# A hybrid decoder layer on eight cores: order and waits of the first tile, the step to the second tile, the attention blocks, and a split last subtile

## The chip, the cores and the metric

The kernel runs on the 8 cores of one Trainium2 chip, one sequence of the batch on each, with no exchange between cores. The metric is the device time in microseconds of the slowest core; lower is better.

## The reference

x is (8, 4096, 1024) in float32. The layer computes

```python
xn = rms_norm(h, mix_norm[l])
proj = jnp.einsum("bsd,dp->bsp", xn, w_in[l]) + b_in[l]
q, k, v, cb, cc, cx, ga, gc = jnp.split(proj, splits, axis=-1)
attn = sliding_window_attention(q, k, v, sinks[l])        # window 128, 8 heads of 64, 2 kv heads
conv = cb * causal_depthwise_conv(cc * cx, conv_w[l])      # 3 taps
merged = (jax.nn.sigmoid(ga) * jnp.einsum("bsc,cd->bsd", attn, w_attn_branch[l])
          + jax.nn.sigmoid(gc) * jnp.einsum("bsc,cd->bsd", conv, w_conv_branch[l]))
h = h + jnp.einsum("bsd,de->bse", merged, w_out[l])
hn = rms_norm(h, ffn_norm[l])
up = causal_depthwise_conv(jnp.einsum("bsd,df->bsf", hn, w_up[l]), ffn_conv_w[l])
gate, val = jnp.split(up, 2, axis=-1)                      # 2816 each
h = h + jnp.einsum("bsf,fd->bsd", jax.nn.silu(gate) * val, w_down[l])
return rms_norm(h, final_norm)
```

## The kernel before

A core's 4096 tokens are 8 tiles of 512, and a tile is 4 subtiles (s) of 128 rows. A first loop over the tiles does the mixer and writes h and the normed rows to HBM; a second loop over the tiles does the ConvFFN. The weights are converted to bf16 by GpSimd's DMAs and stay in W; the mixer's are replaced by the FFN's during the last mixer tile. Each engine has a program of its own, and the engines meet by semaphores with waits written out by hand. `psum_order` gives each result in PSUM one of eight banks in turn, and `bank_free` makes TensorE wait until the result of eight uses before has been read.

TensorE, mixer, tile t: `warm` matmuls on zeros and, in tile 0, the transposes of the normed x (L456, 8 of 128x128 for a subtile); then the projections q0 to q3 and k (`project`, L374, eight matmuls of 512 columns each), v (L473), and the scores of the first query block (L386, pairs of matmuls on 64 rows). Then four times: cx, cc, cb (L374), PV (L405), and the scores of the next block. Tiles 0 and 7 transpose the attention rows on TensorE (L415), tiles 1 to 6 by DMA (SP, L1031). Then ga and gc, and the two branches (L505 reads attnT, L510 reads convT), and w_out (L423, 64 matmuls in 8 banks). In the FFN: up projections L533, down projections L436, a subtile in two halves of 512 columns with 22 matmuls each.

ScalarE: the sums of squares (L552), the scaling of x rows 2 and 3 of tile 0 (L567), the exponential of the sinks (L608, needs cst), q and k out of PSUM (L615, L620), exp of the scores (L588), cx (L629), the sigmoids (L645), Silu (L657). DVE: the scaling of x rows 0 and 1 of tile 0 (L762), the copies of the transposed x into nT (L769, one a subtile; they wait for cst, cbf and L608), the next tile's row scaling `x_rows` (L736), `h_rows` (L746), the mask (L726), cc*cx (L792) and the convolution (L799 to L810), the attention rows (L697 to L713), the gates (L820), w_out's adds (L756), and in the FFN the taps (L849), the down adds (L858) and the last scaling (L864). GpSimd: `root` (L890, L898: 1/sqrt of the mean square), the merge (L940), the products (L981), and the weight loads (L872). SP: all other loads and stores; the DMA transposes of x rows (L1027) into nT, and the stores of the output (L1063).

In tile 0 the order of GpSimd is root 0, root 1, loads 0 and 1, root 2, load 2, root 3, the rest of the loads. ScalarE issues the loads of cbf (identity and masks, needed by the transposes) and of all constants cst at the start; SP issues x rows 0 to 3. Once the last but one weight load has landed, SP loads G1 (the norm's weights by column) and tile 1's x rows. GpSimd computes the roots of tile 1 after its last merge, and DVE does `x_rows(1, s)` among w_out's adds of tile 0: s = 0 behind the adds of subtile 0, s = 1 behind those of subtile 1, and 2 and 3 ahead of those of subtile 3.

Behind the last down projection: DVE adds (L858), ScalarE squares the row of 1024 (L552), GpSimd takes the root, DVE scales (L864), SP stores 512 KB.

Of the kernel before, what the change touches and what calls it, by code (L numbers as in the profile page):

```python
# [12 lines left out]
D = 1024  # L13
# [47 lines left out]
MIX_LOADS = [(0, 1), (1, 1), (2, 2), (4, 2)] + [(i, 3) for i in range(6, 42, 3)] + [(42, 4), (46, 4)]  # L61
# [3 lines left out]
def psum_order(ntiles):  # L65
# [47 lines left out]
def build_nc(ntiles):  # L113
# [15 lines left out]
    with ExitStack() as ctx:  # L129
# [23 lines left out]
        rs = sb("rs", [128, 12], F32)  # L153
        sk = sb("sk", [128, 8], F32)
# [65 lines left out]
        silu_done = newsem("silu_done")  # L220

# [14 lines left out]
        dd_done = newsem("dd_done")  # L236
        fin_done = newsem("fin_done")
# [13 lines left out]
        cst_in = newsem("cst_in")  # L251
        g1_in = newsem("g1_in")
# [43 lines left out]

        ROW_COL = {"x": 0, "h": 4, "o": 8}
# [64 lines left out]
        def tensor_program(pe):  # L362
# [6 lines left out]
            def project(t, it):  # L369
                key = slot_use(t, it)  # L370
                ap = weights(t, it)
                bank_free(pe, key)
                for kc in range(8):
                    ins = pe.matmul(bank(key), ap[:, kc * 128:(kc + 1) * 128], nT[:, kc, :], start=kc == 0, stop=kc == 7)  # L374
                ins.then_inc(full(key)[0], 1)

            def scores(t, qb):
                for pc in ([1] if (t == 0 and qb == 0) else [0, 1]):
                    for kv in range(2):
                        key = ("sc", t, qb, pc, kv)  # L380
                        kcol = (qb + pc) * 128
# [3 lines left out]
                        bank_free(pe, key)  # L385
                        pe.matmul(bank(key), KT[kv * 64:(kv + 1) * 64, kcol:kcol + 128],  # L386
                                  QT[kv * 64:(kv + 1) * 64, :, qb * 128:(qb + 1) * 128],
                                  start=True, stop=True).then_inc(full(key)[0], 1)

            def pv(t, qb):  # L390
# [3 lines left out]
                pe.wait_ge(mk_done, gq + 1)  # L394
                pe.wait_ge(v_done, t + 1)
                if t > 0:
                    pe.wait_ge(kvh_done, 2 * t)
                for kv in range(2):
                    key = ("p%d" % kv, t, qb)
                    b = USE[key] % 8  # L400
                    bank_free(pe, key)
# [25 lines left out]

            def down(t, s, hh, js):
# [22 lines left out]
            for s in range(NSUB):  # L451
# [6 lines left out]
                warm((2, 2, 2, 5)[s])  # L458
            for t in range(ntiles):
                if t == 0:  # L460
                    pe.wait_ge(nT0_done, 4)
                else:
                    for s in range(NSUB):
                        pe.wait_ge(nT_in[s], 16 * t)
                for it in range(5):
                    project(t, it)
# [4 lines left out]
                for s in range(NSUB):  # L471
                    for kc in range(8):
# [4 lines left out]
                for c in range(4):  # L477
                    project(t, 6 + 3 * c)
# [3 lines left out]
                    project(t, 8 + 3 * c)  # L482
                    pv(t, c)
# [8 lines left out]
                for c in range(8):  # L492
# [5 lines left out]
                    if turned(t):  # L498
                        pe.wait_ge(at_done, n_at(t, 3))
                    else:  # L500
# [726 lines left out]
```

## Time and profile before

| | us |
|---|---|
| runs of the kernel, median of 3 | 1691.13 (1691.09 to 2029.57) |
| profiled execution | 1691.85 |
| its span on the slowest core (7) | 1690.3 |
| spans of the eight cores | 1683.5 to 1690.3 |
| from the span's start to the first projection | 23.64 |
| up to w_out of tile 0 | 103.35 |
| TensorE idle between tiles 0 and 1 | 3.58 |
| FFN of the eight tiles | 911.7 |
| behind the last matmul | 8.3 |

A span runs from the first to the last instruction of a core. The run of 2029.57 is one with a lower clock on a whole die; the other two agree to 0.1 us. An operation's duration in the rows is its own; for TensorE the ends are modelled, so the time of a group of matmuls is read from the start of the group to the start of the next. "idle before <- X" is how long the engine stood idle ahead of a row and what released it.

### The profile page before, as it was taken

To read this page: it belongs to the slowest core of one execution; us is meant where nothing else is said; L and a number is where in the kernel's file an instruction comes from. 1 tells how busy PE (TensorE), PEld (TensorE's weight loads), DVE (VectorE), ACT (ScalarE), POOL (GpSimd) and SP (SyncE) were. 2 spreads that over 40 slices of the span, in tenths; PEclk is the share of its full clock that TensorE was granted. 3 is DMA by queue.
4 is the path that set the end of the run, shared out by engine and by line. 5 is a ranking of instruction groups with operands and counts; after the bars stand their busy time and mean duration, and the time that the engine had idled before them with its cause. 6 is when DMAs were issued, how large, how long until landed. Compare 5 with 4: busy or idle time off the path is not lost.

```text
span 1690.3 us, 28908 instructions; the slowest of 8 cores (1683.5 to 1690.3 us)
## 1 busy us (share of the span) xinstructions
PE 1668.7 (99%) x8339; PEld 766.3 (45%) x8339; DVE 959.2 (57%) x1418; ACT 688.6 (41%) x1383; POOL 530.5 (31%) x903
## 2 busy tenths in 40 slices
PE   7999999999999999999999999999999999999998
PEld 3434444444444444444444444444444444444443
DVE  2545464545546564627738647557377385574672
ACT  3434343443434343425515425345155253352451
POOL 4130413131221303234414424234144143342440
PEclk8999999999999999999999999999999999999999
DMA  8983130404050322679921120120211201201201
GB/s 155 166 202 83 41 120 11 149 7 150 14 150 14 94 69 57 132 123 214 151 63 63 26 100 1 38 88 1 64 63 26 92 9 38 88 1 51 75 1 50
DMA packets 115178, 128.49 MB, mean 76 GB/s; under 512 B 79056, under 2 KB 79312, under 8 KB 115024
## 3 DMA queue, kind: packets, MB, share of 16 engines
q1 hardware_dynamic: 99120, 95.96, 18.1%
q0 software_dynamic: 15616, 30.41, 11.4%
q8 instruction: 72, 1.18, 0.3%
q14 instruction: 82, 0.67, 0.1%
q10 hardware_dynamic: 288, 0.26, 0.1%
HBM read 96.21 MB, written 41.94 MB: 82 GB/s over the span
## 4 chain that ended last, share of the span: by engine, by line
PE 97%; DVE 1%; DMA 1%; issue 1%; POOL 0%; ACT 0%; SPq 0%; DVEq 0%; POOLq 0%; ACTq 0%
PE ps L533 36%; PE ps L374 27%; PE ps L436 18%; PE ps L423 6%; PE ps L505 3%; PE ps L510 3%; PE ps L386 1%; PE ps L405 1%; PE ps L473 1%; DMA s_X<-x 1%; DMA s_nT<-s_xsb 0%; DVE s_tmp L804 0%; DVE s_nT L769 0%; PE ps L415 0%; POOL s_W L872 0%
## 5 line engine op out<-in xcount | busy, mean ns | idle before, releaser
L533 PE MATMUL ps<-s_hnT,s_W 128*128 128x512 bf16 x2816 | 609.1, 379 | 0.0
L849 DVE SCALAR_TENSOR_TENSOR s_tmp<-ps,s_cst,s_tmp 128x511 f32<-128x511 f32 x704 | 478.3, 742 | 117.4 <-POOL s_tmp L989 102.1
L374 PE MATMUL ps<-s_nT,s_W 128*128 128x512 bf16 x2112 | 478.9, 382 | 5.9 <-DMA s_nT<-s_xsb 3.6
L533 PEld LDWEIGHTS ps<-s_hnT,s_W 128*128 128x128 bf16 x2816 | 275.5, 98 | 332.3
L670 ACT ACTIVATE s_tmp<-ps,s_cst 128x512 f32<-128x512 f32 x352 | 241.1, 687 | 223.8 <-PE ps L533 216.7
L374 PEld LDWEIGHTS ps<-s_nT,s_W 128*128 128x128 bf16 x2112 | 202.6, 98 | 258.5 <-issue 28.7
L981 POOL TENSOR_TENSOR s_actT<-s_tmp,s_tmp 128x512 bf16<-128x512 f32 x176 | 224.3, 1275 | 126.4 <-ACT s_tmp L657 126.1
L820 DVE TENSOR_TENSOR s_tmp<-ps,s_tmp 128x512 f32<-128x512 f32 x128 | 88.3, 691 | 193.0 <-PE ps L505 182.4
L940 POOL TENSOR_TENSOR s_mergedT<-s_tmp,s_tmp 128x512 bf16<-128x512 f32 x64 | 102.9, 1608 | 219.0 <-DVE s_tmp L820 219.0
L645 ACT ACTIVATE s_tmp<-ps,s_cst 128x512 f32<-128x512 f32 x128 | 87.0, 687 | 182.8 <-PE ps L374 182.7
L552 ACT ACTIVATE s_tmp<-s_X 128x1024 bf16<-128x1024 f32 x32 | 33.8, 1057 | 252.5 <-DVE s_X L858 252.5
L890 POOL TENSOR_SCALAR s_va<-s_ss 128x1 f32<-128x1 f32 x96 | 23.4, 244 | 352.0 <-ACT s_tmp L552 256.6
L858 DVE TENSOR_TENSOR s_X<-ps,s_X 128x512 f32<-128x512 f32 x64 | 43.9, 692 | 144.1 <-PE ps L436 143.0
L657 ACT ACTIVATE s_tmp<-s_tmp 128x512 f32<-128x512 f32 x176 | 110.6, 628 | 28.4 <-DVE s_tmp L849 28.4
L989 POOL TENSOR_TENSOR s_tmp<-s_tmp,s_fx 128x2 f32<-128x2 f32 x308 | 59.6, 195 | 193.1 <-ACT s_tmp L670 191.3
L423 PE MATMUL ps<-s_W,s_mergedT 128*128 128x512 bf16 x512 | 111.8, 379 | 0.0
L552 ACT ACTIVATE s_PT<-s_X 128x1024 bf16<-128x1024 f32 x60 | 63.1, 1052 | 96.1 <-DVE s_X L756 96.0
L588 ACT ACTIVATE s_PT<-ps 128x512 bf16<-128x512 f32 x126 | 65.1, 602 | 75.1 <-PE ps L386 75.0
L436 PE MATMUL ps<-s_W,s_actT 128*128 128x512 bf16 x384 | 93.3, 379 | 0.0
L864 DVE SCALAR_TENSOR_TENSOR s_X<-s_X,s_rs,s_G 128x1024 f32<-128x1024 f32 x32 | 41.1, 1285 | 87.2 <-POOL s_rs L898 87.2
L930 POOL COPY s_cxh<-s_CX 128x2 f32<-128x2 f32 x32 | 6.4, 201 | 233.1 <-DVE s_CX L792 233.1
L436 PE MATMUL ps<-s_WDq,s_actT 128*128 128x512 bf16 x320 | 79.5, 379 | 0.0
(83 smaller groups left out, 1287.2 us busy)
## 6 DMA issues: line engine op xcount, KB each, us to landing
s_X<-x SPq DMA_DIRECT2D x32, 512.0 KB, 6.0
h<-s_X SPq DMA_DIRECT2D x32, 512.0 KB, 3.1
s_X<-h SPq DMA_DIRECT2D x32, 512.0 KB, 5.7
out<-s_X SPq DMA_DIRECT2D x32, 512.0 KB, 2.6
s_W<-wst POOLq DMA_DIRECT2D x24, 512.0 KB, 13.0
s_W<-wst POOLq DMA_DIRECT2D x12, 768.0 KB, 36.7
hn<-s_xsb SPq DMA_DIRECT2D x32, 256.0 KB, 3.1
s_W<-wres POOLq DMA_DIRECT2D x2, 1024.0 KB, 68.7
```

Source lines behind the costliest of these rows:

```text
L374: ins = pe.matmul(bank(key), ap[:, kc * 128:(kc + 1) * 128], nT[:, kc, :], start=kc == 0, stop=kc == 7)
L423: ins = pe.matmul(bank(key), mergedT[:, kc, s * 128:(s + 1) * 128], W[:, NI_MIX + kc, hh * 512:(hh + 1) * 512], start=kc == 0, stop=kc == 7)
L436: ins = pe.matmul(bank(key), actT[:, j, s * 128:(s + 1) * 128], ap[:, hh * 512:(hh + 1) * 512], start=j == 0, stop=j == 21)
L533: ins = pe.matmul(bank(key), W[:, m, kc * 128:(kc + 1) * 128], hnT[:, kc, :], start=kc == 0, stop=kc == 7)
L552: act.activation(out=junk, in_=src, func=AF.Square, scale=1.0 / 32.0, accum_out=ss[:, col:col + 1]).then_inc(sq_done, 1)
L645: act.activation(out=tmp[(2 * c + i) % 6][:], in_=bank(key), func=AF.Sigmoid, bias=cc(C_BIAS + ITEMS[18 + 3 * c + i][2]), scale=1.0).then_ ...
L657: act.activation(out=tmp[2 * j % 6][:], in_=tmp[2 * j % 6][:], func=AF.Silu).then_inc(silu_done, 1)
L670: act.activation(out=tmp[m % 6][:], in_=bank(key), func=AF.Identity, scale=cc(C_FW + m * 3 + 2)).then_inc(fa_done, 1)
L820: dve.tensor_tensor(out=x[:], in0=bank((kind, t, c)), in1=x[:], op=ALU.mult).then_inc(gm_done, 1)
L849: dve.scalar_tensor_tensor(out=a[:, lo:T], in0=bank(("up", t, m))[:, 0:T - lo], scalar=cc(C_FW + m * 3 + kk), in1=a[:, lo:T], op0=ALU.mult ...
L940: pool.tensor_tensor(out=mergedT[:, c, :], in0=tmp[2 * c % 6][:], in1=tmp[(2 * c + 1) % 6][:], op=ALU.add).then_inc(mg_done, 1)
L981: pool.tensor_tensor(out=actT[:, j, :], in0=tmp[2 * j % 6][:], in1=tmp[(2 * j + 1) % 6][:], op=ALU.mult).then_inc(act_done, 1)
```

## The change

It has these parts. (1) Constants: ScalarE's queue loads only the 8 columns GM at the start (`gm_in`); SP loads x0, x1, cbf, x2, x3, then the rest of cst. (2) Weights: the first four loads are of one item each, and GpSimd's order is root 0, loads 0 to 2, root 1, loads 3 and 4, root 2, load 5, root 3, the rest. (3) DVE copies the transposed x subtile by subtile as `x0_turned`, which waits for GM only, the first two right behind the scaling of rows 0 and 1. (4) TensorE's order in tile 0: transposes 0, warm 2, transposes 1, warm 3, then the first half (256 rows) of q0, transposes 2, first half of q1, transposes 3, first halves of q2 and q3, and, when all of nT is there, the four second halves. (5) `scores` and `pv` have no waits of their own between matmuls; `scores_ready` and `pv_ready` wait ahead, for scores and CX before PV (for the first block before the last subtile of v). The branches' waits for attnT and convT stand at c = 0 alone. (6) Tile 1's four `x_rows` stand ahead of all w_out adds of tile 0, and SP loads G1 between x rows 2 and 3 of tile 1. (7) The last subtile's second down half is two quarters of 256 columns in banks of their own; squares are summed in three parts (`ssl`), G1 is multiplied in ahead of the root, the last scaling is shared by ScalarE (columns 0 to 511, with a store of its own) and DVE.

The diff, without declarations and repeated context:

```diff
-MIX_LOADS = [(0, 1), (1, 1), (2, 2), (4, 2)] + [(i, 3) for i in range(6, 42, 3)] + [(42, 4), (46, 4)]
+MIX_LOADS = [(0, 1), (1, 1), (2, 1), (3, 1), (4, 2)] + [(i, 3) for i in range(6, 42, 3)] + [(42, 4), (46, 4)]
...
+    order.append(("dd", ntiles - 1, 3, 2))
...
+            def scores_ready(t, qb):
+
+                if qb == 0:
+                    pe.wait_ge(qk_done, 5 * t + 5)
+                    if t > 0:
+                        pe.wait_ge(kvh_done, 2 * t - 1)
+                for pc in ([1] if (t == 0 and qb == 0) else [0, 1]):
+                    for kv in range(2):
+                        bank_free(pe, ("sc", t, qb, pc, kv))
+                bank_free(pe, ("cx", t, qb))
...
-                        pe.wait_ge(qk_done, 5 * t + 5)
-                        if t > 0:
-                            pe.wait_ge(kvh_done, 2 * t - 1)
-                        bank_free(pe, key)
...
+            def pv_ready(t, qb):
+                pe.wait_ge(mk_done, 4 * t + qb + 1)
+                if qb == 0:
+                    pe.wait_ge(v_done, t + 1)
+                    if t > 0:
+                        pe.wait_ge(kvh_done, 2 * t)
+                for kv in range(2):
+                    bank_free(pe, ("p%d" % kv, t, qb))
...
+            def down_last(q):
+
+                key = ("dd", L, 3, 1 + q)
+                bank_free(pe, key)
+                for j in range(22):
+                    ap, n = w_down(j)
+                    ins = pe.matmul(bank(key)[:, 0:256], actT[:, j, 384:512], ap[:, 512 + q * 256:768 + q * 256],
+                                    start=j == 0, stop=j == 21)
+                ins.then_inc(full(key)[0], 1)
...
+            turn_x0(0)
+            warm(2)
+            turn_x0(1)
+            warm(3)
+            pe.wait_ge(nT0_done, 2)
+            project_half(0, 0)
+            turn_x0(2)
+            project_half(1, 0)
+            turn_x0(3)
+            project_half(2, 0)
+            project_half(3, 0)
+            pe.wait_ge(nT0_done, 4)
+            for g in range(4):
+                project_half(g, 1)
...
+                    if s == 3:
+                        scores_ready(t, 0)
...
-                    project(t, 6 + 3 * c)
+                    project(t, 6 + 3 * c, ready=True)
...
+                    pv_ready(t, c)
+                    if c < 3:
+                        scores_ready(t, c + 1)
...
+            def square_last():
+
+                k = out_slot(L, 3)[0]
+                for i, (lo, hi) in enumerate(LAST_PARTS):
+                    act.wait_ge(dd_done, 8 * L + 6 + i + 1)
+                    act.wait_ge(sq_done, n_row("o", L, 1 if i == 0 else 2) + max(i - 1, 0))
+                    if i == 0:
+                        act.wait_ge(rs_done, n_row("o", L - 1, 3))
+                    act.activation(out=tmp[5 - i % 2][:].bitcast(BF16)[:, 0:hi - lo], in_=X[:, k, lo:hi], func=AF.Square,
+                                   scale=1.0 / 32.0, accum_out=ssl[:, i:i + 1]).then_inc(sq_done, 1)
+                act.wait_ge(rs_done, n_row("o", L, 3))
+                act.wait_ge(gx_done, 3)
+                act.activation(out=X[:, k, 0:512], in_=tmp[0][:], func=AF.Copy, scale=rs[:, 11:12]).then_inc(la_done, 1)
+                act.wait_ge(la_done, 1)
+                act.dma_start(out=out_d[S_TOK - 128:S_TOK, 0:512], in_=X[:, k, 0:512]).then_inc(la_out, 16)
+                act.wait_ge(la_out, 16)
...
+            for s in range(NSUB):
+                if s < 2:
+                    dve.wait_ge(rs_done, n_row("x", 0, s))
+                    dve.wait_ge(x_in[s], 16)
+                    dve.tensor_scalar(out=xsb[s][:], in0=X[:, s, :], scalar1=rs[:, s:s + 1], scalar2=0.0,
+                                      op0=ALU.mult, op1=ALU.add).then_inc(x0v_done, 1)
+                else:
+                    x0_turned(s - 2)
+            x0_turned(2)
+            x0_turned(3)
...
                 if t == 0:
                     dve.wait_ge(g1_in, 16)
+                    for s in range(NSUB):
+                        x_rows(1, s)
                 for s in range(NSUB):
-                    if t == 0 and s == 3:
-                        x_rows(1, 2)
-                        x_rows(1, 3)
                     wout(t, s)
-                    if t == 0 and s < 2:
-                        x_rows(1, s)
...
             root("x", 0, 0)
-            root("x", 0, 1)
             load_mixer(0)
             load_mixer(1)
+            load_mixer(2)
+            root("x", 0, 1)
+            load_mixer(3)
+            load_mixer(4)
             root("x", 0, 2)
-            load_mixer(2)
+            load_mixer(5)
             root("x", 0, 3)
```

## Rows read from the trace of the kernel before

**Rows 1.** Page, head and part 1: engines' busy us, share of span, instructions
```profile
span 1690.3 us, 28908 instructions; the slowest of 8 cores (1683.5 to 1690.3 us)
...
PE 1668.7 (99%) x8339; PEld 766.3 (45%) x8339; DVE 959.2 (57%) x1418; ACT 688.6 (41%) x1383; POOL 530.5 (31%) x903
```

**Rows 2.** Timeline, 0 to 40 us: start, us, engine, line, operation, [idle before]
```profile
8.32 0.55 POOL L898 TENSOR_TENSOR s_rs<-s_va,s_mhalf 128x1 f32<-128x1 f32 x1
...
13.15 0.75 DVE L762 TENSOR_SCALAR s_xsb<-s_X,s_rs 128x1024 bf16<-128x1024 f32 x1 [3.34 <-POOL s_rs L898]
...
14.05 1.01 PE L456 MATMUL ps<-s_cbf,s_xsb 128*128 128x128 bf16 x8 [2.94 <-DVE s_xsb L762]
...
18.76 4.62 DVE L769 TENSOR_TENSOR s_nT<-ps,s_cst 128x1024 bf16<-128x1024 bf16 x4 [4.86 <-ACT s_sk L608]
...
23.64 10.48 PE L374 MATMUL ps<-s_nT,s_W 128*128 128x512 bf16 x40 [2.03 <-DVE s_nT L769]
...
33.96 1.95 PE L473 MATMUL ps<-s_W,s_nT 128*128 128x128 bf16 x32
```

**Rows 3.** Half a us: PE, PEld, DVE, ACT, POOL busy; PEclk, DMA share, GB/s
```profile
20.50:21.00 0.50, 0.50 (x2) 0.18 (x1) 0.50 (x1) 0.00 (x0) 0.50 (x1) 0.59 0.88 86
```

**Rows 4.** Page, part 6: queue, count, KB each, median us to landing
```profile
s_W<-wst POOLq DMA_DIRECT2D x2, 256.0 KB, 5.6
...
s_AC<-s_arow SPq DMA_TRANSPOSE x24, 2.5
```

**Rows 5.** Line L872, window of the last mixer weight load
```profile
L872 POOL DMA_DIRECT2D s_W<-wres x1: 747/747/747, 28.0 to 28.0; - x1
...
DMA to landing us min/median/max: 72.6/72.6/72.6
```

**Rows 6.** Timelines between tiles 0 and 1, and the start of tile 3
```profile
103.35 13.98 PE L423 MATMUL ps<-s_W,s_mergedT 128*128 128x512 bf16 x64
...
108.37 1.53 POOL L898 TENSOR_TENSOR s_rs<-s_va,s_mhalf 128x1 f32<-128x1 f32 x1 [0.21 <-POOL s_va L890]
...
114.73 2.47 DVE L736 SCALAR_TENSOR_TENSOR s_xsb<-s_X,s_rs,s_G 128x1024 bf16<-128x1024 f32 x2
...
120.91 11.65 PE L374 MATMUL ps<-s_nT,s_W 128*128 128x512 bf16 x40 [3.58 <-DMA s_nT<-s_xsb]
132.40 1.95 PE L473 MATMUL ps<-s_W,s_nT 128*128 128x128 bf16 x32
...
308.20 8.80 PE L374 MATMUL ps<-s_nT,s_W 128*128 128x512 bf16 x40
```

**Rows 7.** Line L1027, 116 to 119 us: tile 1's last two DMA transposes
```profile
L1027 SPq DMA_TRANSPOSE s_nT<-s_xsb x2: 1217/1224/1230, 116.1 to 117.5; - x2
...
DMA to landing us min/median/max: 3.1/3.1/3.1
```

**Rows 8.** Timelines of the attention blocks, tiles 0, 1, 3 and 7
```profile
48.29 0.61 PE L386 MATMUL ps<-s_QT,s_KT 64*128 64x512 bf16 x4
...
134.28 0.92 PE L386 MATMUL ps<-s_QT,s_KT 64*128 64x512 bf16 x4
...
348.53 0.76 DVE L713 TENSOR_TENSOR s_arow<-ps,s_rcp 128x256 bf16<-128x256 f32 x2 [0.17 <-DVE s_rcp L702]
...
352.05 1.02 PE L505 MATMUL ps<-s_AC,s_W 128*128 128x512 bf16 x4
...
707.81 0.75 PE L386 MATMUL ps<-s_QT,s_KT 64*128 64x512 bf16 x4
```

**Rows 9.** Timeline behind the last matmul
```profile
1682.08 0.69 DVE L858 TENSOR_TENSOR s_X<-ps,s_X 128x512 f32<-128x512 f32 x1 [4.06 <-PE ps L436]
1683.03 1.06 ACT L552 ACTIVATE s_tmp<-s_X 128x1024 bf16<-128x1024 f32 x1 [8.35 <-DVE s_X L858]
...
1685.80 1.28 DVE L864 SCALAR_TENSOR_TENSOR s_X<-s_X,s_rs,s_G 128x1024 f32<-128x1024 f32 x1 [3.04 <-POOL s_rs L898]
```

**Rows 10.** Page, part 5: group L657: busy, mean ns of one, idle before
```profile
L657 ACT ACTIVATE s_tmp<-s_tmp 128x512 f32<-128x512 f32 x176 | 110.6, 628 | 28.4 <-DVE s_tmp L849 28.4
```

More of the change, by code:

```diff
@@ L457, in tensor_program, with project_half @@
                 ins.then_inc(full(key)[0], 1)
-                warm((2, 2, 2, 5)[s])
+            def project_half(g, half):
+                key = ("q", 0, g)
+                ap = weights(0, g)
+                lo = half * 256
+                for kc in range(8):
+                    ins = pe.matmul(bank(key)[:, lo:lo + 256], ap[:, kc * 128:(kc + 1) * 128], nT[:, kc, lo:lo + 256],
+                                    start=kc == 0, stop=kc == 7)
+                if half == 1:
+                    ins.then_inc(full(key)[0], 1)
+            turn_x0(0)
[12 more added lines that the diff above has]
+                project_half(g, 1)
             for t in range(ntiles):
-                if t == 0:
-                    pe.wait_ge(nT0_done, 4)
-                else:
+                if t > 0:
                     for s in range(NSUB):
                         pe.wait_ge(nT_in[s], 16 * t)
-                for it in range(5):
+                for it in range(4 if t == 0 else 0, 5):
                     project(t, it)
@@ L542, in tensor_program @@
                     for hh in range(2):
-                        down(t, s, hh, range(22))
+                        if t == L and s == 3 and hh == 1:
+                            down_last(0)
+                            down_last(1)
+                        else:
+                            down(t, s, hh, range(22))
         def scalar_program(act):
@@ L854, in vector_program @@
                     dve.wait_ge(h_in[k], 16 * (turn + 1))
+                    if t == L and s == 3:
+                        rows_last()
+                        break
                     for hh in range(2):
@@ L1004, in gpsimd_program @@
                 for s in range(NSUB):
-                    root("o", t, s)
+                    if t == L and s == 3:
+                        root_last()
+                    else:
+                        root("o", t, s)
         def sync_program(sp):
@@ L1062, in store_out @@
                 r0 = t * T + s * 128
-                sp.dma_start(out=out_d[r0:r0 + 128, :], in_=X[:, k, :]).then_inc(o_out[k], 16)
-            for s in range(NSUB):
-                load_x(0, s)
+                lo = 512 if t == L and s == 3 else 0
+                sp.dma_start(out=out_d[r0:r0 + 128, lo:D], in_=X[:, k, lo:D]).then_inc(o_out[k], 16)
+            load_x(0, 0)
+            load_x(0, 1)
+            sp.dma_start(out=cbf[:], in_=cbf_d).then_inc(cbf_in, 16)
+            load_x(0, 2)
+            load_x(0, 3)
+            sp.dma_start(out=cst[:, 0:C_GM], in_=cst_d[:, 0:C_GM]).then_inc(cst_in, 16)
             for t in range(ntiles):
@@ L1077, in sync_program @@
                     for s in range(NSUB):
+                        if t == 0 and s == 3:
+                            sp.dma_start(out=G1[:], in_=cst_d[:, C_G1:C_G1 + D]).then_inc(g1_in, 16)
                         load_x(t + 1, s)
```

85 lines of the change are left out of this document (59 added, 26 removed).

## The prediction

> **What bounds the kernel now.** I read the views in this order. The page's busy row: TensorE is busy for 1668.7 of 1690.3 us [rows 1]. An edit elsewhere is worth only what it takes out of TensorE's 21.6 idle us, out of matmuls at the low clock, or out of waits between matmuls. The page's head: the slowest core sets the time, the quickest needs 1683.5 [rows 1]; this is core 7, whose rows I read. The timeline of the start: the first projection begins at 23.64, 40 matmuls and V follow [rows 2]. Between tiles 0 and 1 TensorE has its one large gap, 3.58 us, ended by a DMA transpose [rows 6]. Then the attention blocks [rows 8], and the tail behind the last matmul [rows 9]. Up and down projections, over half of the span, aren't touched, but for the last of them.
>
> The sum is made against the profiled execution: 1691.85 us, span 1690.3. The median of the runs, 1691.13, is 0.7 below it.
>
> **Part 1, the start.** Before: DVE's copies into nT start at 18.76, after 4.86 idle for ScalarE's L608, thus for all of cst and for ScalarE's scaling of rows 2 and 3. Four copies take 4.62, 1.15 each; TensorE then projects q0 to q3 and k, up to the V group at 33.96 [rows 2]. At the high clock eight matmuls of 512 columns take 1.73 (40 of them 8.63: 8.80 less the modelled overlap at the end [rows 6]), so k began at 32.23.
>
> After, on core 7: x rows 0 and 1 come as before; cbf and cst leave their way, for which I count 0.3. xsb1 was scaled by 13.15 + 0.75 = 13.9 [rows 2], now 13.6. Its transposes take 1.0 at the low clock, to 14.75. DVE's copies of subtiles 0 and 1 end at 13.65 + 2 x 1.15 = 16.0, and `warm(3)` fills TensorE until then (3 x 512 columns at 1.2 GHz, 1.28). From 16.1 TensorE has work without a gap. A half is 8 x 256 columns: 1.7 us at the low clock, 0.87 at the high one. Its order: half 0, transposes 2, half 1, transposes 3, halves 2 and 3, second halves. The clock decides. Before, it rose within 20.50 to 21.00 in a stretch of transposes and warm-ups, was lost again behind the 2 us gap ahead of 23.64 (the 40 matmuls take 10.32 to V's start, 1.69 over 8.63) [rows 2, 3]. After, TensorE is busy from 13.75 on, so I let it rise by 20.8: half 0 to 17.8, transposes 2 to 18.8, half 1 to 20.5, transposes 3 to 21.3, halves 2 and 3 to 23.1, 32 second halves of 0.109 to 26.6. DVE's last copy is there at 22.5. Gain 32.23 - 26.6 = 5.6. Were the clock up at 17.4, k would begin at 25.0, gain 7.2; were it up only behind the first halves, 28.4, gain 3.8. Cores differ in this, so I take **6.0**.
>
> The cover of this is the weights. The first load took 5.6 to land, issued behind root 1 [rows 4]; now it is issued behind root 0, at 8.32 + 0.55 = 8.9 [rows 2], and even with 7 us in x's traffic it is there by 16. GpSimd issues five loads around root 1 and one more between roots 2 and 3, as before; roots 2 and 3 are due only for turns at 17.8 and 20.5. The stream of loads is as long as before and starts 4 us earlier with more queued, so its last one, landed at 28.0 + 72.6 = 100.6 [rows 5], moves to about 95.5. It is needed by w_out, which started at 117.33 - 13.98 = 103.35 and moves to 97: still hidden by 1.5. Without that cover each us it is late costs one. The constants on SP (cst behind all of x) are needed first by ScalarE's q0, after 22: nothing.
>
> **Part 2, tile 0 to tile 1.** Before: DVE's last two row scalings of tile 1 (L736) wait behind w_out's adds, to 114.73 + 2.47 = 117.2; the last transpose is issued at 117.5 and lands 3.1 later [rows 6, 7]. TensorE, done at 117.33, goes on at 120.91 at the low clock: 40 matmuls until V at 132.40, 11.49 us where tile 3's take 8.63. After, all four scalings stand ahead of the adds. GpSimd's roots for tile 1 are done by 108.37 + 1.53 = 109.9 [rows 6]; the first is used at 106.9, four scalings of 1.28 end at 112.0; SP's four transposes, each 1.22 to issue, go out by 112.1, and the last lands at 115.2, 2.1 us before 117.33. The x load of subtile 3 stands behind G1's now but was the last of the four anyway, and the loads, released by a weight load, come about 5 us earlier while TensorE comes 6 earlier: of the 2.1 that leaves 1. DVE's adds of w_out start 5 us later; w_out has eight banks, and q0 of tile 1 needs the first only at 117.33. Gain 3.58 + 0.2 for the gap's edges, and 11.49 - 8.63 = 2.86 for the clock: **6.6** on core 7 (less on cores that didn't lose the clock, but they aren't last). Bounds: 0 if the wait stays as long as it was, 6.6 if it goes.
>
> **Part 3, waits around scores, PV and branches.** A scores block is busy for 0.61 in tile 0, with two waits a matmul, and from 0.92 (the first) to 0.75 (the last) in the 28 blocks of tiles 1 to 7, with three; their mean is 0.87 [rows 8]. With no wait between the matmuls I expect 0.55, so on paper 28 x 0.3 = 8.4 us. I take nearly none of it. In tile 3 DVE ends the last attention row at 348.53 + 0.76 = 349.29; its DMA transpose takes 2.5 [rows 4], to 351.9 with SP's step, and TensorE needs it for L505 at 352.05. From the first mask on DVE's chain has only its own latencies in it. So TensorE would arrive early and wait. Over the six tiles with DMA transposes the distance is 0.15 to 0.45 (one stands in the rows); tiles 0 and 7, with TensorE's transposes, already wait for the same chain. Sum: 3 x 0.1 + 3 x 0.4, less 0.05 a tile for the waits that now stand inside V: 1.5 - 0.4, taken as **1.0**, between 0 and 2. The waits that the branches lose are on semaphores reached long before: nothing. The wait for the CX bank stands ahead of PV now; it may hold TensorE by 0.1, inside the slack just named.
>
> **Part 4, the tail.** Before: the last matmul ends at 1682.0, then add 0.69, square 1.06, root, scaling 1.28 up to 1687.08, store [rows 9]. After, 256 columns are left for the last piece. The add: 0.38 to 0.42 (L713's two of 128x256 take 0.76 [rows 8]), -0.27. The square: 1.06 for 1024 elements and 0.63 for 512 [rows 9, 10] put 256 at 0.4, -0.65. The scaling is split, DVE's half beside ScalarE's, which at 0.63 is the longer, -0.6. GpSimd's add takes the place of its scale. The stores move the same bytes by two queues: 0. TensorE issues 44 matmuls of 256 columns for 22 of 512: +0.06. **1.5**, between 1.0 and 1.9.
>
> Sum: 6.0 + 6.6 + 1.0 + 1.5 = 15.1. The span falls from 1690.3 to 1675.2, the profiled run from 1691.85 to 1676.8, the median from 1691.1 to **1676.0**.
>
> **Rivals.**
> (a) The clock stays low through the new start, since transposes and half-width matmuls don't raise it. All at half speed: 21.5 (behind transposes 3) + 3.4 + 6.8 = 31.7, gain 0.5; raised in between, 3.8. For it: the four transposes of before fell into a stretch that rose only near 21 [rows 3]. Against: it rose. Time 1678 to 1681.5, middle 1680. Beside this stands a rule of the Trainium skill ("TensorE: Matmul & The Clock Gate", Part 4: PE-mode transpose): TensorE's transposes don't count as busy for the clock gate. By that rule the first term would be 0.5 to 3.8; the trace leaves it open, since warm-ups stood between the transposes.
> (b) The waits come off in full because DVE's chain moves with TensorE. Part 3 is 8.4, time 1668.6. Against: L505 stands 0.15 behind the landing.
> (c) The gap before tile 1 stays, x rows or a transpose being late. Part 2 gives 0 to 2, time 1680.6 to 1682.6.
> (d) Weights are late in tile 0, since x, constants and weights share the engines; 3 to 5 us of part 1 go back. Time 1679 to 1681.
> (e) Slower: PV's new wait for DVE's CX operation (3 a tile, 24 in all) closes a loop, and TensorE follows DVE. It decides from 15.1/24 = 0.63 us a block; at 0.8 the time is 1676 + 19 = 1695. Against: DVE reads PV's result only behind four more operations of the convolution, so a late PV doesn't hold the chain.
>
> **How the numbers follow.** Forecast 0.55; (a) 0.17; (b) 0.06; (c) 0.08; (d) 0.12; (e) 0.02. The bounds of parts 1, 3 and 4 put the forecast's own case at 1672 to 1680. With (a), (c) and (d), 8 in 10 are held by **1671 to 1682**; (b), (e) and the end of (c) are outside. 2% is 33.8 us, about what a measurement of this kernel can tell from no change. All best bounds together give 7.2 + 6.6 + 8.4 + 1.9 = 24, and (e) needs 2 us a block to lose it: faster 0.01, same 0.98, slower 0.01.
>
> **What would show it.** k near 26 (32.2 before) and the granted clock at the high level from 21 on; no idle time ahead of tile 1's L374, and its 40 matmuls in 8.6; scores blocks near 0.5 and, new, some tenths of idle time ahead of L505 in tiles 1 to 6, released by the transpose; 6.8 from the last matmul to the end (8.3 before); less spread over the cores. It is wrong if k starts after 29, if tile 1 waits again, or if tiles 1 to 6 are each a us shorter with no idle time ahead of L505.

## The result, and the profile after

| | before | after |
|---|---|---|
| runs, median | 1690.59 (6 runs, from 1689.84) | 1681.27 (6 runs, from 1680.73) |
| median without the highest ones | 1690.08 (5 runs) | 1681.02 (5 runs) |
| ratio, without them | | 0.9946 [0.9931, 0.996] |
| profiled execution | 1691.85 | 1681.02 |
| its span, slowest core | 1690.3 (core 7) | 1679.5 (core 0) |
| spans of the eight cores | 1683.5 to 1690.3 | 1676.8 to 1679.5 |

The median fell by 9.3 us, the profiled execution by 10.8, where 15.1 was forecast. (The highest runs, 2029.57 before, 1771.8 and one more of 2018.86 after, are ones with a lower clock on a whole die, and neither the ratios nor the medians of the experiments below hold any.) Here the span is cut at five starts that both kernels have, on the core that is the slowest after (0) and on the one that was before (7). V is the group that projects v.

| stretch, us | core 0 before | after | gained | core 7 before | after | gained |
|---|---|---|---|---|---|---|
| start to V of tile 0 (Part 1) | 33.64 | 27.58 | 6.06 | 33.96 | 26.74 | 7.22 |
| V of tile 0 to w_out | 69.38 | 69.28 | 0.10 | 69.39 | 69.50 | -0.11 |
| w_out to tile 1's first projection (Part 2) | 17.71 | 14.13 | 3.58 | 17.56 | 13.90 | 3.66 |
| this projection to V of tile 1 (Part 2) | 11.45 | 8.63 | 2.82 | 11.49 | 8.63 | 2.86 |
| V of tile 1 to the first up projection (Part 3) | 637.64 | 641.30 | -3.66 | 637.73 | 641.10 | -3.37 |
| the rest: FFN and tail (Part 4) | 920.18 | 918.58 | 1.60 | 920.17 | 918.53 | 1.64 |

The stretches of Parts 1, 2 and 4 came out near their terms, and the one from V to w_out, which has no term, stayed as it was. The stretch of Part 3, seven mixer tiles, was to be 1.0 us shorter and is 3.4 to 3.7 longer.

The page of after, its head and part 1 (columns as in [rows 1]):

```profile
span 1679.5 us, 28623 instructions; the slowest of 8 cores (1676.8 to 1679.5 us)
...
PE 1659.6 (99%) x8387; PEld 766.0 (46%) x8387; DVE 960.4 (57%) x1422; ACT 689.6 (41%) x1388; POOL 531.9 (32%) x906
```

TensorE is still busy for all but 19.9 us: 10.8 us of span are gone, 9.1 of them as busy time. By stretches (core 7 before, core 0 after) 3.1 of the 9.1 are in the start, which also has six warm-ups fewer, and 2.9 in tile 1's first 40 matmuls, at the high clock now. The last 3.2 are in the seven tiles, and they are no gain: busy time fell there from 637.4 to 634.2, but idle time rose from 0.4 to 7.1. Waits that stood between single matmuls counted as busy time, and gathered they show as idle time.

The timeline of the start on core 0 (columns as in [rows 2]):

```profile
12.08 0.61 PE L486 MATMUL ps<-s_cbf,s_xsb 128*128 128x128 bf16 x8 [1.41 <-DVE s_xsb L873]
...
15.08 1.87 PE L495 MATMUL ps<-s_nT,s_W 128*128 128x256 bf16 x8 [1.63 <-DMA s_W<-wst]
...
25.86 1.89 PE L382 MATMUL ps<-s_nT,s_W 128*128 128x512 bf16 x8
```

L486 are transposes (here subtile 1's), L495 halves, L382 is k. The first half (15.08) is one us earlier than forecast, though it waits 1.63 for weights: the x rows came earlier still. k starts at 25.86, where 26.2 was forecast.

The same stretch by the us, core 0 and then core 7 (columns as in [rows 3]):

```profile
14.00:15.00 1.00, 0.00 (x0) 0.00 (x0) 0.19 (x1) 1.00 (x3) 0.42 (x2) 0.63 1.07 184
...
20.00:21.00 1.00, 1.00 (x8) 0.75 (x6) 0.53 (x1) 0.00 (x0) 1.00 (x2) 0.50 1.20 182
21.00:22.00 1.00, 1.00 (x11) 0.90 (x9) 0.69 (x1) 0.00 (x0) 1.00 (x2) 0.95 1.01 131
```

```profile
16.00:17.00 1.00, 0.90 (x6) 0.70 (x7) 0.00 (x0) 0.60 (x1) 1.00 (x2) 0.59 0.94 158
17.00:18.00 1.00, 0.91 (x13) 0.70 (x10) 0.00 (x0) 0.65 (x2) 1.00 (x3) 1.00 1.13 141
```

The third number from the end is PEclk. On core 0 the clock fell within 14 to 15, in the wait for weights, and is back at the high level at 21, as forecast (20.8). On core 7 it is back just before 17: hence the 7.22 instead of 6.06. The prediction had worked this case out as well: with the clock up at 17.4, k at 25.0 and a gain of 7.2, and on core 7 k starts at 25.02.

Between tiles 0 and 1, core 0 (answers to [rows 6]); the second fence is line L1157, tile 1's four DMA transposes (answers to [rows 7]):

```profile
96.86 13.98 PE L442 MATMUL ps<-s_W,s_mergedT 128*128 128x512 bf16 x64
...
104.51 1.45 POOL L1007 TENSOR_TENSOR s_rs<-s_va,s_mhalf 128x1 f32<-128x1 f32 x1 [0.21 <-POOL s_va L999]
106.19 1.28 DVE L820 SCALAR_TENSOR_TENSOR s_xsb<-s_X,s_rs,s_G 128x1024 bf16<-128x1024 f32 x1 [0.65 <-POOL s_rs L1007]
...
110.99 8.79 PE L382 MATMUL ps<-s_nT,s_W 128*128 128x512 bf16 x40
```

```profile
L1157 SPq DMA_TRANSPOSE s_nT<-s_xsb x4: 1231/1240/1342, 102.6 to 107.6; - x4
...
DMA to landing us min/median/max: 3.1/3.2/3.4
```

The gap of 3.58 is gone: the last transpose, issued at 107.6, lands about 3.2 later, at 110.8, while w_out ends at 110.8. The forecast had 1 us to spare there, the chip has none: w_out to tile 1's first projection takes 13.81 where nothing is late, and up to 14.42 on the eight cores.

Where TensorE waits in the whole kernel, core 0 (us in total, times, longest):

```profile
PE ps L424 <- DVE s_CX L901: 3.0, 7, 0.5
PE ps L528 <- issue: 2.2, 7, 0.4
```

Both rows are new, and each comes seven times: once in each of tiles 1 to 7. L528 is V: 24 of its matmuls, then 0.3 to 0.4 idle, then 8.

The tail's chain, from the last matmuls on (start, us, what), answers to [rows 9]:

```profile
1668.01 4.82 PE ps L453 x44
...
1672.92 0.44 DVE s_X L839
...
1675.30 0.72 ACT s_X L673
```

6.67 from the last matmul (1672.83) to the end, 8.33 before.

### The profile page after: what moved, and what is told of

It reads as the page before. It is cut to its first block, busy times and chain, and to the rows that moved or that the text cites. A ratio compares the mean times of both kernels' runs of the same rounds, so it can differ in the third digit from the quotient of the medians.

```text
span 1679.5 us, 28623 instructions; the slowest of 8 cores (1676.8 to 1679.5 us)
## 1 busy us (share of the span) xinstructions
PE 1659.6 (99%) x8387; PEld 766.0 (46%) x8387; DVE 960.4 (57%) x1422; ACT 689.6 (41%) x1388; POOL 531.9 (32%) x906
## 4 chain that ended last, share of the span: by engine, by line
PE 95%; DVE 2%; issue 1%; DMA 1%; ACT 1%; DVEq 0%; POOL 0%; POOLq 0%; ACTq 0%
PE ps L592 36%; PE ps L382 24%; PE ps L465 18%; PE ps L442 7%; PE ps L563 3%; PE ps L569 3%; PE ps L528 1%; PE ps L401 1%; PE ps L424 1%; DVE s_tmp L913 1%; PE ps L495 1%; DMA s_W<-wst 0%; DVE s_CX L901 0%; ACT s_PT L651 0%; PE ps L453 0%
## 5 line engine op out<-in xcount | busy, mean ns | idle before, releaser
L382 PE MATMUL ps<-s_nT,s_W 128*128 128x512 bf16 x2080 | 469.3, 379 | 1.6 <-DVE s_AC L919 0.8
L382 PEld LDWEIGHTS ps<-s_nT,s_W 128*128 128x128 bf16 x2080 | 198.3, 98 | 253.9 <-issue 25.3
```

## What happened in the seven tiles

Tile 2 in both kernels, the same stretch: end of V, first scores, first mask, first PV. Before, core 7:

```profile
224.64 1.95 PE L473 MATMUL ps<-s_W,s_nT 128*128 128x128 bf16 x32
226.52 0.90 PE L386 MATMUL ps<-s_QT,s_KT 64*128 64x512 bf16 x4
...
230.50 1.23 DVE L726 TENSOR_TENSOR s_PT<-s_PT,s_cbf 128x2048 bf16<-128x2048 bf16 x1 [3.05 <-ACT s_PT L588]
...
232.54 0.65 PE L405 MATMUL ps<-s_Vt,s_PT 128*128 128x65 bf16 x16
...
237.05 1.22 DVE L726 TENSOR_TENSOR s_PT<-s_PT,s_cbf 128x2048 bf16<-128x2048 bf16 x1
...
239.32 0.65 PE L405 MATMUL ps<-s_Vt,s_PT 128*128 128x65 bf16 x16
```

After, core 0:

```profile
212.24 1.50 PE L528 MATMUL ps<-s_W,s_nT 128*128 128x128 bf16 x24
214.12 0.61 PE L528 MATMUL ps<-s_W,s_nT 128*128 128x128 bf16 x8 [0.38 <-issue]
214.66 0.61 PE L401 MATMUL ps<-s_QT,s_KT 64*128 64x512 bf16 x4
...
218.64 1.23 DVE L810 TENSOR_TENSOR s_PT<-s_PT,s_cbf 128x2048 bf16<-128x2048 bf16 x1 [3.05 <-ACT s_PT L651]
...
221.02 0.64 PE L424 MATMUL ps<-s_Vt,s_PT 128*128 128x65 bf16 x16 [0.47 <-DVE s_CX L901]
...
221.30 1.61 DVE L913 SCALAR_TENSOR_TENSOR s_tmp<-s_CX,s_cst,s_tmp 128x512 f32<-128x512 f32 x2
...
225.19 1.22 DVE L810 TENSOR_TENSOR s_PT<-s_PT,s_cbf 128x2048 bf16<-128x2048 bf16 x1
...
227.43 0.65 PE L424 MATMUL ps<-s_Vt,s_PT 128*128 128x65 bf16 x16
```

From the first scores to the first mask both take 3.98, and from mask to mask both take 6.55: DVE's chain has the same length, and between the two masks of after DVE stands idle only for its own results, 0.17 to 0.18 at a time. What changed is its anchor. V to scores was 1.88 and is 2.42 here, since `scores_ready(t, 0)`, seven waits in all, now stands ahead of V's last subtile and holds matmuls that could run. Its first wait, for q and k out of PSUM, is met only at 213.25 (ScalarE's last copy of k), so late that the rest is paid in the open. Counted from V the first mask stands at V + 5.86 before and at V + 6.40 after: 0.54 later. This tile is among the worst: over tiles 1 to 7 of all cores V to scores takes 2.33 to 2.42, 0.47 more than before in the mean, and 7 x 0.47 is 3.3 us. In return the scores' own waits are gone (0.54 from start to start instead of 0.83), but TensorE then runs into DVE's pace and spends the gain on the 0.47 ahead of the first PV and in longer projections: from the end of a scores block to the next PV it takes 5.30 and 5.42 in the next two blocks of this tile, 5.19 before. I call this theory T: DVE's chain, hung on the first scores, paces these tiles. Its rival R: PV's new wait for the CX bank paces them (rival (e) in small).

## The experiments

Three chips did the runs, each with runs of the kernel before beside them. On the second and third the cores of one die took 930 to 934 us in the last stretch (918.6 to 926.6 on the other die, 918.6 on the first chip), at a granted clock near 0.99 over the span, in the kernel before as well. So runs of different chips are compared by their ratio to before, and stretches by the median over the cores. The ratios' intervals are about 0.0013 to each side, 2 us: totals that differ by less are told apart by the stretches, if at all. Edits are made to the changed kernel, and where it is said to another edit of it.

| kernel | chip | us | before beside it | ratio | tile 0: V to w_out | w_out to tile 1 | tiles 1 to 7 |
|---|---|---|---|---|---|---|---|
| changed kernel (first result) | | 1681.02 | 1690.08 | 0.9946 | 69.32 | 14.05 | 641.20 |
| e1_late_scores_wait | 1 | 1680.42 | 1691.24 | 0.9934 [0.992, 0.9948] | 70.58 | 14.83 | 637.92 |
| e2_cx_wait_back | 1 | 1683.48 | 1691.24 | 0.9954 [0.9941, 0.9966] | 70.63 | 14.23 | 640.38 |
| e3_both | 1 | 1682.28 | 1691.24 | 0.9940 [0.9928, 0.9952] | 70.68 | 14.28 | 637.93 |
| e4_old_waits | 1 | 1681.39 | 1691.24 | 0.9942 [0.993, 0.9953] | 71.05 | 14.32 | 638.11 |
| a0_changed_again | 2 | 1693.64 | 1702.51 | 0.9947 [0.9934, 0.996] | 69.75 | 14.34 | 641.24 |
| e7_no_halves | 2 | 1695.35 | 1702.51 | 0.9958 [0.9944, 0.9972] | 69.23 | 14.41 | 641.13 |
| e8_x_rows_back | 2 | 1699.47 | 1702.51 | 0.9982 [0.9972, 0.9993] | 69.63 | 17.56 | 641.19 |
| e10_late_wout_split | 2 | 1690.60 | 1702.51 | 0.9930 [0.9918, 0.9943] | 69.16 | 14.43 | 637.95 |
| e5_late_one_tap_less | 3 | 1687.13 (one run) | 1705.21 | | 69.19 | 14.29 | 632.69 |
| e6_old_one_tap_less | 3 | 1690.05 (one run) | 1705.21 | | 69.78 | 14.26 | 635.75 |
| e9_loads_back | 3 | 1698.34 | 1705.21 | 0.9961 [0.9948, 0.9974] | 70.10 | 14.05 | 641.25 |
| e11_split_x_early | 3 | 1693.38 | 1705.21 | 0.9933 [0.992, 0.9946] | 69.16 | 14.69 | 637.93 |

**The wait inside V.** e1 moves it behind V:

```diff
                 for s in range(NSUB):
-                    if s == 3:
-                        scores_ready(t, 0)
...
+                scores_ready(t, 0)
```

> The changed kernel with one edit: the waits for the first scores block of a tile stand behind V's last subtile, not ahead of it. Theory T (the anchor): DVE's chain from the first mask to the last attention row, 6.53 us a block, paces TensorE; it starts with the first scores, and these came 0.53 us later behind V's start (2.42 rather than 1.89), since seven waits behind k's evacuation hold V's last subtile. So the first scores come back to V + 1.9, each of tiles 1 to 7 is 0.5 shorter, about 3.5 us in all: 1677.8 where the changed kernel has 1681.3. Theory R (the wait for the CX bank ahead of PV, seven stalls of 0.42 to 0.47 listed as PV waiting for DVE's CX operation): the stalls stay and the time is within 1 us of the changed kernel's, 1680.5 to 1681.5.

The seven tiles take 637.92, 3.3 less, on every core. Tile 3 of e1 on core 5:

```profile
303.19 1.95 PE L526 MATMUL ps<-s_W,s_nT 128*128 128x128 bf16 x32
305.07 0.61 PE L401 MATMUL ps<-s_QT,s_KT 64*128 64x512 bf16 x4
...
311.39 0.65 PE L424 MATMUL ps<-s_Vt,s_PT 128*128 128x65 bf16 x16 [0.42 <-DVE s_CX L900]
...
317.84 0.65 PE L424 MATMUL ps<-s_Vt,s_PT 128*128 128x65 bf16 x16
```

V to scores is 1.88 again. The idle time ahead of the first PV stays (0.42), and yet the whole 3.3 us are won back: R has nothing left to explain. The total followed in part only: 1680.4 where 1677.8 was expected, and a ratio of 0.9934 against 0.9946, about 2 us, with intervals that overlap. The rest went into waits in tile 0 (below).

**PV's wait for CX.** e2 takes `bank_free(pe, ("cx", t, qb))` out of `scores_ready` and lets `project` wait for that bank, as before; e3 does this and e1's edit.

> The changed kernel with one edit: the wait for the CX bank stands ahead of the CX projection again, behind PV and scores. T: PV starts 0.45 earlier in each first block, but the next block's CC projection then waits that much longer for the bank that DVE's convolution frees; nothing gained, 1681.3 within 0.7. R: PV's stall is gone and each of seven tiles is 0.45 shorter, about 3 us: 1678.

> Both edits of the two kernels before it in one. T: as the late scores wait alone, 1677.8 within 0.7, since TensorE stays paced by DVE. R: as the CX wait alone, 1678. If both are right in part, it is below either, near 1675.

e2 gives 640.38, 0.8 less than the changed kernel; e3 gives 637.93, the same as e1. The same places in tile 2, core 0, of e2, and the first PV of this tile in e3:

```profile
213.67 1.50 PE L527 MATMUL ps<-s_W,s_nT 128*128 128x128 bf16 x24
215.35 0.61 PE L527 MATMUL ps<-s_W,s_nT 128*128 128x128 bf16 x8 [0.18 <-issue]
215.89 0.61 PE L400 MATMUL ps<-s_QT,s_KT 64*128 64x512 bf16 x4
```

```profile
220.51 0.64 PE L423 MATMUL ps<-s_Vt,s_PT 128*128 128x65 bf16 x16 [0.31 <-issue]
```

The 0.8 us of e2 are V's: `scores_ready(t, 0)` has one wait less there, six instead of seven, and V to scores takes 2.22 to 2.25 instead of 2.33 to 2.42. That is 0.12 a tile in the mean, 0.87 in seven tiles. So one more wait gathered at this place costs about 0.12 us, and T explains e2 too. The wait for CX was also not what most of the idle time ahead of PV is: with it gone, this falls from 0.42 to 0.31 (medians of e1 and e3), and the other waits gathered there stay. The 0.11 are lost again one block later: from first scores to first PV and from there to the second PV e1 takes 6.31 + 6.45, e3 6.20 + 6.57. R falls. The totals of e2 and e3, 1683.5 and 1682.3, lie above what T had said (1681.3 and 1677.8), by the same waits in tile 0.

**All waits as before.** e4 puts back the waits of `scores`, `pv` and the branches, and keeps the other parts of the change.

> The changed kernel with all waits of scores, PV and branches as they were before the change: this weighs that part of the change. From the traces of before and after (core 0: V of tile 1 to the up projections takes 637.64 before and 641.30 after) the old waits are worth 3.7 us: T expects 1677.7, with scores blocks near 0.8 again, V + 1.9 for the first scores, and 35.2 from V to the first branch matmul. If the part were worth the 1.0 that the prediction gave it, it would be 1682.3; if the waits saved in full (8.4), 1689.

638.11, so part (5) of the change costs 3.1 us in this kernel, and in e1's form it gains 0.2. The kernel before takes 637.71 (median); what makes the 0.4 between it and e4 no run shows. The total of e4, 1681.4 for an expected 1677.7, has the waits in tile 0 as well. In one tile of e4 (core 5, tile 3) stands the wait that Part 3 of the prediction named, ahead of the first branch:

```profile
340.49 1.02 PE L558 MATMUL ps<-s_AC,s_W 128*128 128x512 bf16 x4 [0.18 <-DMA s_AC<-s_arow]
```

It is there in single tiles, and isn't what makes e1 and e4 equal in sum.

**Does DVE pace?** Under T the old waits, spread among the matmuls, should cost time as soon as DVE is quicker. e5 is e1, and e6 is e4, each with one of the four operations of the convolution cut to 2 of its 512 columns; the convolution is wrong by that tap. It is one of the two in the line 221.30 above, and the pair then takes 1.07 instead of 1.61.

```diff
-  dve.scalar_tensor_tensor(out=a[:], in0=cx[:, k:k + T], ...
+  w = T if k == 1 else 2
+  dve.scalar_tensor_tensor(out=a[:, 0:w], in0=cx[:, k:k + w], ...
```

> The kernel with the late scores wait, with the second tap of the mixer's convolution done on 2 columns rather than 512 (so that tap is left out of the rest): DVE's chain loses 0.65 of its 6.53 us a block and nothing else changes. To be read together with the kernel after it: the stretch from tile 1's V to the first up projection. T says DVE's chain paces TensorE in both kernels' parents (637.9 with the late waits, 638.1 with the old waits, where the waits cost the same). With DVE out of the way TensorE's own work decides: here 1.89 + 0.54 + 5.19 + 3 x (0.58 + 0.53 + 5.19) + 0.49 + 6.9 = 33.9 from V to the first branch matmul, 34.3 with the first block's wait for CX, where it is 35.1 now; 7 tiles make 632 to 633. If the waits' cost were hidden elsewhere, for instance in TensorE's sequencer, it stays at 637 to 638.

> The changed kernel with all waits of scores, PV and branches as before the change, and the same tap left out as in the kernel before it. T: scores blocks of 0.80 now bound TensorE: 35.0 from V to the first branch matmul rather than 35.2, so 636 to 637 for the seven tiles, 4 more than with the late waits. That difference is what the waits between matmuls are worth once DVE doesn't pace; at DVE's full work it is 0.2. The other theory (sequencer): both kernels equal within 0.5.

632.69 and 635.75: DVE's lighter block shortens e1 by 5.2 us and e4 by 2.4, and with it the same edit of the waits is worth 3.1 us, where it is worth 0.2 without. (One run each, but the eight cores of a run lie within 632.6 to 632.9 and 635.6 to 636.4.) The 3.1 is less than the 4 expected. Blocks of tile 3 on core 5, e5 first, then e6:

```profile
309.82 5.35 PE L382 MATMUL ps<-s_nT,s_W 128*128 128x512 bf16 x24
315.01 0.65 PE L424 MATMUL ps<-s_Vt,s_PT 128*128 128x65 bf16 x16
315.59 0.61 PE L401 MATMUL ps<-s_QT,s_KT 64*128 64x512 bf16 x4
...
321.32 0.65 PE L424 MATMUL ps<-s_Vt,s_PT 128*128 128x65 bf16 x16
```

```profile
317.76 0.65 PE L424 MATMUL ps<-s_Vt,s_PT 128*128 128x65 bf16 x16
318.33 0.85 PE L405 MATMUL ps<-s_QT,s_KT 64*128 64x512 bf16 x4
...
324.31 0.65 PE L424 MATMUL ps<-s_Vt,s_PT 128*128 128x65 bf16 x16
```

TensorE alone needs 6.31 us a block without waits between matmuls (315.01 to 321.32) and 6.55 with them (317.76 to 324.31); over all tiles and cores the three steps from PV to PV take 6.31 each in e5 and 6.66, 6.54 and 6.48 in e6 (medians). DVE's full chain needs 6.53 to 6.55. e5 gives part of its lead back ahead of the first PV: from the first scores to it 6.31, where e6 takes 6.02. The old waits filled TensorE's block up to about DVE's pace: taking them away uncovers DVE, and next to nothing is won.

**The halves.** e7 projects q0 to q3 whole once nT is complete, with warm-ups of 2 and 5 between the transposes instead.

> The changed kernel without halves: the transposes of subtiles 2 and 3 are followed by 2 and 5 warm-ups, and q0 to q3 are projected in full when all of nT is there. From the trace of the changed kernel: the last transposes would end 1.9 + 1.9 earlier at best but wait for their rows at 16.5 and 17.7; DVE's last copy would be ready near 19.5 to 20, four full projections take 6.9 at the high clock and up to 10 with part of them at the low one. So V of tile 0 begins 1.5 to 4 us later than with halves (27.6 on core 0, median 26.2), 28 to 30, if the first weights are there; the median is 1683 to 1685. If the halves bring nothing because weights or the clock set V's start, it stays within 1 of the changed kernel's beside it.

V of tile 0 starts at 28.30 (median) against 25.88 beside it, and the total is 1.7 us longer; 0.5 comes back behind V, as the last weight load is no longer late for w_out (69.23 against 69.75). The intervals of the totals overlap, so the 2.4 us at V are the firmer number: of Part 1's 6 us the halves are about 2. I put the rest down to the copies freed of cst and of ScalarE's L608, the earlier transposes and the earlier weight loads; only for the last is there a run (e9). The start of e7 on core 6:

```profile
15.17 1.01 PE L486 MATMUL ps<-s_cbf,s_xsb 128*128 128x128 bf16 x8 [1.08 <-ACT s_xsb L628]
16.11 1.06 PE L474 MATMUL ps<-s_PT,s_ones 128*64 128x512 bf16 x2
17.11 1.03 PE L486 MATMUL ps<-s_cbf,s_xsb 128*128 128x128 bf16 x8
18.07 1.29 PE L474 MATMUL ps<-s_PT,s_ones 128*64 128x512 bf16 x5
...
19.95 8.58 PE L382 MATMUL ps<-s_nT,s_W 128*128 128x512 bf16 x39 [0.59 <-DVE s_nT L853]
```

All 40 matmuls run at the high level here (8.63 from the first to V, and 8.91 on core 7; one of the 40 has no record, so if it is the first, the gap is nearer 0.4 than 0.59). The granted clock came up within 18 to 19 (0.50 before, 0.93 in it, 1.00 behind it), behind a stretch of transposes and warm-ups without a gap. Before, on core 7, it had been coming up by 21 as well and was lost again behind the gap of 2.03 [rows 2, 3]. Halves aren't needed to keep the clock; they are worth the time that they fill.

**x_rows.** e8 puts tile 1's row scalings back among w_out's adds.

> The changed kernel with tile 1's row scalings back among w_out's adds (0 behind subtile 0, 1 behind 1, 2 and 3 ahead of 3). As before the change: w_out to tile 1's q0 takes 17.6 rather than 14.1, and on cores that lose the clock in the gap the 40 matmuls take 11.5 rather than 8.6. So 3.5 on every core, 6.4 on the worst; slowest core 1681.3 + 6 = 1687. If the time stays within 2, the order of the scalings isn't what closed the gap.

The gap is back, though x and the roots come earlier than before:

```profile
112.87 8.79 PE L382 MATMUL ps<-s_nT,s_W 128*128 128x512 bf16 x39 [3.65 <-DMA s_nT<-s_xsb]
```

5.8 us longer than the changed kernel beside it, and Part 2 said 6.6. 3.2 of them are the gap; behind it one more part is the clock, which fell on some cores (the 40 matmuls take 8.63 to 11.42).

**The weights.** e9 issues the first weight loads behind the roots again.

> The changed kernel with GpSimd's first weight loads back behind root 1 (loads 0 to 2), root 2 (3, 4) and root 3 (5). Each load is issued 3 to 4 us later. If the first weights set the end of the first half (TensorE waits 0.8 to 2.3 us for them now), V of tile 0 comes 3 us later (26.2 to 29) and the last load is later too, by 2 to 3, in front of w_out: in all 3 to 6 us more than the changed kernel, ratio to before 0.9965 to 0.998. If the early loads only take bandwidth from the x rows, the x rows land earlier now, and the time is within 1 us of the changed kernel's (ratio 0.9947).

0.9961, where the changed kernel has 0.9946 and 0.9947: about 2.4 us, below the 3 to 6 expected and with overlapping intervals. The stretches agree: V starts at 27.77 (median) instead of 25.88 in a0, and V to w_out takes 70.10 instead of 69.75. On core 0 the first half then starts at 16.32, and a second wait follows:

```profile
16.32 1.86 PE L495 MATMUL ps<-s_nT,s_W 128*128 128x256 bf16 x8 [3.44 <-DMA s_W<-wst]
...
22.50 4.53 PE L495 MATMUL ps<-s_nT,s_W 128*128 128x256 bf16 x40 [0.50 <-DMA s_W<-wst]
```

In e1 to e4 the other end of the stream of loads was late. w_out of tile 0 needs the last load, and TensorE stood idle ahead of it for 0.3 to 2.8 us in e1, and for nothing on two cores up to 3.6 on another in e2; the table has it as 70.6 and more from V to w_out, 69.2 to 69.3 where nothing is late. e4, with the old waits, has it too, so it isn't the edit of the waits. Nor is it that chip alone: the changed kernel again (a0, second chip) waits 0.4 to 1.3 for that load on four cores, in its first result only one core did (0.5). The changed kernel wasn't run on the first chip, so what makes it 0.5 in one run and 3.6 in another stays open. e1 on core 6:

```profile
97.78 15.40 PE L442 MATMUL ps<-s_W,s_mergedT 128*128 128x512 bf16 x64 [2.78 <-DMA s_W<-wres]
```

e10 is e1 with one more edit, w_out of tile 0 in two passes over its eight banks: the chunks of the last load come in the second pass only.

```diff
+                    pe.wait_ge(mg_done, 4)
+                    for s in range(NSUB):
+                        for hh in range(2):
+                            wout(0, s, hh, range(0, 4))
...
+                    pe.wait_ge(mg_done, 8)
+                    for s in range(NSUB):
+                        for hh in range(2):
+                            wout(0, s, hh, range(4, 8))
```

> The kernel with the late scores wait, and tile 0's w_out in two passes: chunks 0 to 3 of all eight banks first, with the last but one weight load alone, then chunks 4 to 7 behind the last load. W: the idle time ahead of w_out (0.9 to 2.8 on the slow cores of the late scores wait's profile) goes and none replaces it, as the second pass comes 6.9 us later; the median is 1 to 2.5 below that kernel's 1681.3, so 1679 to 1680, and 1.5 to 5 below the changed kernel's beside it, with tiles 1 to 7 at 637.9. N: the same as the late scores wait alone.

V to w_out is 69.16 to 69.24 on all eight cores, the seven tiles take 637.95, and the time is 1690.60 against 1693.64 for the changed kernel beside it; the slowest run of one is quicker than the quickest of the other. Another wait stays as it was: TensorE stands for up to 1.3 us ahead of tile 1 for the transpose of an x row (0.9 on core 0), and w_out to tile 1's first projection takes 13.96 to 15.31, 13.81 to 15.00 in a0. e11 is e10, and SP starts tile 1's loads one weight load earlier.

> The kernel with the late scores wait and w_out in two passes, and SP issues tile 1's x rows one weight load earlier (behind the last but two). In the two-pass kernel TensorE still waits 0.2 to 1.5 us for a transposed x row ahead of tile 1 (13.96 to 15.32 from w_out to q0, 13.81 without a wait), behind x loads that share the engines with the last weights. Expected if late x rows are the cause: w_out to q0 at 13.8 to 14.1, 0.5 to 1 us below the two-pass kernel (ratio to before 0.9930), so about 0.9925, as the last weights have 6.9 us to spare. If GpSimd's roots and DVE's scalings, 1.9 us apiece, are the cause: unchanged.

No gain: 0.9933 against 0.9930, and w_out to tile 1 takes 14.69. The landings show why. On core 0 SP issues the four x loads at 81.6 to 83.6 instead of 88.7 to 90.8, and the first lands 6.5 us earlier (89.9, 96.5 in e10). But the fourth lands at 102.9, where it landed at 102.4, and the last weight load at 102.0 instead of 96.3. On the other cores the fourth lands between 1.8 earlier and 1.3 later. So the row that came last isn't there any sooner; that the early loads and the weights hold each other up is my reading, and no run takes it apart. e10 has the lowest ratio of the kernels that compute the whole layer, 0.7% below the kernel before; from e11 and e1 the intervals don't set it apart.

## Why the prediction was right, and which step was wrong

The time, 1681.3, lies within the range of 1671 to 1682, near its end, and 5 us above the 1676.0. That it lies within is partly luck: the forecast's own case was given 1672 to 1680, and the room above 1680 was there for rivals (a), (c) and (d), none of which made these 5 us. By its steps:

- **Part 1** (6.0): 6.06 on core 0, 7.22 on core 7, by the road described: no wait for cst, the halves as filling, the clock up at 21 on core 0. Smaller things went another way. On core 0 x came 2 us earlier than on the core of the forecast, but the first weights landed 7.2 after their issue (5.6 in [rows 4]), so that TensorE stood for 1.6: these two nearly cancelled. On core 7 the clock rose 4 us earlier than forecast.
- **Part 2** (6.6): 6.40 and 6.52. e8 gives 5.8 for it alone.
- **Part 4** (1.5): 1.60 to 1.66. No run takes this part alone.
- **Part 3** (1.0 gained): 3.4 to 3.7 lost. This is the step that failed, by 4.4 to 4.7 us, nearly all that is missing. The sentence at fault is the one that put the waits inside V at 0.05 a tile. They cost 0.47 (0.54 in tile 2), since their first one is met late and six more queue behind it at about 0.12 each, with V's last eight matmuls behind all of them; e1 wins 3.3 us back by moving them. It was wrong also in what hangs on it: I had seen that DVE's chain starts with the first mask, and hadn't asked what the change does to the first mask. The second error is the place. I let TensorE meet DVE at L505, once a tile; it meets it in every block, within the projections. The sign that I asked for, idle time ahead of L505, isn't there in the changed kernel.
- **The size on paper** (0.3 a block) was near: 6.55 less 6.31 is 0.24. (The 0.87 that it starts from is a mean of durations; from start to start the 28 blocks of core 7 take 0.80 in the mean, and 0.54 after, so 0.26 a block and 7.4 us in all.) That nearly none of it would be kept was right, for a related reason: DVE's pace. The 0.1 for the CX wait ahead of PV was right too (0.11, e3).
- **Rivals.** (b) and (e) didn't happen; e2 and e3 rule (e) out. (c) didn't, but the transposes land with no time to spare. (d) did in small: 1.6 ahead of the first half, and ahead of w_out nothing on core 0, 0.5 on core 5 and up to 2.8 in e1. The forecast's 1.5 us of cover is 0.7 on core 0 (the last load lands at 96.14, w_out starts at 96.86) and less on four other cores. (a), the clock staying low, didn't: it rose on both cores, on core 0 by 21 in a stretch that from 15.08 on holds only halves and transposes. So half-width matmuls don't keep it down. Whether the transposes in such a stretch help, no run shows: they never stand alone, in e7 as before with warm-ups between them. The rule of the Trainium skill that transposes don't count as busy for the clock gate ("TensorE: Matmul & The Clock Gate", Part 4: PE-mode transpose) is neither borne out nor refuted here.

## What to carry to other kernels

A wait that is gathered from several places into one costs what is queued behind it: ask when its last semaphore is met, and put it behind the last work that doesn't need it. Before waits between matmuls are taken away, compare TensorE's block without them (here 6.31) with the other engines' (DVE 6.53): only the distance between the longer of the two and the block as it is can be won. TensorE's busy share of 99% doesn't answer this, as waits between matmuls count as busy time in it. And where one engine paces a loop, what counts of an edit ahead of the loop is by how much it moves that engine's first operation.

## What was not expected of the hardware

- A semaphore wait that is met already isn't free for TensorE. A scores block of four matmuls with three waits each (0.65 to 1.01 from start to start, core 7 before) takes 0.54 without any. Over a whole block it is 0.24 (e5 against e6, the blocks shown). Gathered ahead of V's last subtile or ahead of PV, one wait more or less is 0.12 and 0.11 (e2, e3).
- The last operation of GpSimd's root, 128x1, takes 0.55 to 0.57 with no row scaling beside it and 1.34 and 1.45 where it overlaps one of DVE's (core 0 after, 104.51 above). The last two of the four scalings wait for it, 0.65 each.
- The same kernel's last mixer weights are late by nothing on two cores and by 3.6 us on another (e2). A cover of 1.5 us against a stream of loads, read from one core, isn't cover for eight.
